# A gated attention and pooling decoder layer on eight cores: merge panels from whole fp32 to split products, with a ring of rounded parts, GpSimd remainders and a last panel in pieces

## The chip, the cores and the metric

The program runs on the eight cores of one Trainium2 chip, cores 0 to 3 on one die and 4 to 7 on the other. The time is the device time of the slowest core in microseconds; the median of three runs stands for a kernel. The engines of a core are TensorE (PE, its weight loads apart as PEld), VectorE (DVE), ScalarE (ACT), GpSimd (POOL) and SyncE (SP), which issues the loads. All times below are of core 2, the slowest in the profiled execution.

## The reference

One layer over 1024 tokens of width 1024, then a last norm:

```python
h = rmsnorm(x, norm1_g[l])
proj = h @ w_in[l]                       # q, k/v of three branches, gates, pooling input u, merge
merge = sigmoid(proj[..., o_merge:]).reshape(B, S, N_MIXERS, D_MODEL)
a = nsa_attention(q, ...) @ w_attn_proj[l]       # compressed, selected and window branches
b = pool_mixer(u_pool, ...) @ w_pool_proj[l]     # trailing means over 2, 4, 8, 16 tokens
x = x + (merge[..., 0, :] * a + merge[..., 1, :] * b) @ w_out[l]
h = rmsnorm(x, norm2_g[l])
x = x + square(relu(h @ w_ff1[l])) @ w_ff2[l]    # 1024 -> 4096 -> 1024
return rmsnorm(x, final_g)
```

There are 8 query heads of 64 in 2 groups of 4, and each group has its own keys and values. "Merge" is 2048 columns of the input projection: with 512 columns a panel these are the four merge panels of this case.

## The kernel before, in words

Each core computes 128 of the 1024 tokens (its own) and the keys and values of all tokens that these need. The weights of its own tokens' projections, of mixers, output projection and feed-forward stream from memory as panels of 512 KB quarters. A quarter is 128 x 1024 fp32 and holds two k tiles of 512 columns. `ORDER` lists all quarters in the order of use. SP loads them into five raw places, one panel each (`raw_slot`); `load_quarter` (L463) waits for the first merge panel until the query panel's quarter is used, for merge panels 1 to 3 until the values are done, and from the mixers on until TensorE has used the quarter five panels earlier.

Products run on rounded numbers. ScalarE makes the rounded part of a quarter (`split_hi`, L543, tile `w_hi`, eight places of a quarter each), VectorE the remainder over the raw quarter in its raw place (`split_lo`, L378, tile `w_lo`), and TensorE adds three products (`three`, L1166 to L1168): rounded by rounded, rounded by remainder, remainder by rounded. Every rounded part waits until the quarter that had its place is used (`wait_hi_free`). Three panels are an exception. Merge panels 1 to 3 (`whole`, PM + 1 to PM + 3) are multiplied in fp32 as they arrive, L1404, by `own_f`, the fp32 tokens that VectorE adds up from their two parts at L994.

The stages around the change are these. Group 0 of the heads: selected scores (L878), then window scores (L869), each with a softmax of which ScalarE does the exponential (L640) and VectorE mask, shift and scaling (L914); beside them GpSimd computes the trailing means (L529 to L538) and TensorE the first merge panel. Then the pooling product with its two parts `yh` and `yl` (L1029), and a loop of fourteen turns: TensorE turns a block of probabilities (L1435), ScalarE rounds it to `pth` (L543), VectorE makes the remainder `ptl` (L953), TensorE multiplies both by the values (L1447, L1448). The same follows for group 1, whose selected scores are computed within the loop of group 0. Merge quarters stand between these pieces on TensorE (`merge_quarter`). Behind the second loop come the two mixer panels (PAB, PAB + 1) with `yh`, `yl` and the attention's output, the output projection, and sixteen feed-forward panels. The last panel is a down panel: 512 columns over four k tiles, then the other 512; for each half VectorE adds the residual (x, L1149) and multiplies the gain (L1152), ScalarE squares and sums (L759), and after the root both scale a half of y (L1160, L765), which SP stores.

The order is written out by hand. Each engine has its own program of straight code and loops; in the two loops a table of turn numbers says behind which `pth` ScalarE rounds a quarter, and behind which `ptl` VectorE makes a remainder. Nothing is scheduled by a planner, and engines wait for each other by counting semaphores: `hi_done` counts rounded parts, `lo_done` remainders, `pan_mm` quarters used.

Of the kernel before, what the change touches and what calls it, by code (L numbers as in the profile page):

```python
# [86 lines left out]
def whole(n):  # L87

    return PM < n < PAB


SPLIT = [q for q in ORDER if not whole(q[0])]


def split_count(n, j):
    return SPLIT.index((n, j)) + 1


def build_program(nc):
# [25 lines left out]
    with ctx:  # L125
# [53 lines left out]
        def hi_at(n, j):  # L179

            if n <= PU:
                return j
            if n == PM:
                return (4, 5, 6, 0)[j]
            return (4 + j) if (n - PAB) % 2 else (1, 2, 3, 0)[j]
# [41 lines left out]
        sum3, _ = place("sum3", [P, 2])  # L227
# [13 lines left out]
        own_f = at("own_f", [P, KT, P], U[7] + 3 * UNIT // 4)  # L241
# [33 lines left out]
        x2 = at("x2", [P, 2, HALF], U[2])  # L275
        y_out = at("y_out", [P, 2, HALF], U[2] + 4096)
        sq_junk = at("sq_junk", [P, 2, HALF], RSTD_ROW_AT)

# [13 lines left out]
        own_hi_done, own_lo_done, own_f_done = sem("own_hi_done"), sem("own_lo_done"), sem("own_f_done")  # L292
        hi_done, lo_done = sem("hi_done"), sem("lo_done")
# [51 lines left out]
        def wait_hi_free(eng, n, j):  # L345

            if n == PQ:
                if j < 2:
                    eng.wait_ge(ka_mm, 4)
                else:  # L350
                    eng.wait_ge(kw_mm, 2 * (j - 1))
            elif n == PU:
                wait_quarter_free(eng, PQ, j)
            elif n == PM:
                if j < 3:
                    eng.wait_ge(v_mm, TT - FAR)
                else:
                    wait_quarter_free(eng, PU, 0)
            elif n == PAB:
                if j < 3:  # L360
                    wait_quarter_free(eng, PU, j + 1)
                else:
                    wait_quarter_free(eng, PM, 3)
            elif n == PAB + 1:
                wait_quarter_free(eng, PM if j < 3 else PM + 3, j)
            elif n > PAB + 1:
                wait_quarter_free(eng, n - 2, j)
# [7 lines left out]
        def split_lo(eng, n, j):  # L375
# [3 lines left out]
                              ALU.subtract).then_inc(lo_done, 1)  # L379
# [55 lines left out]
        def turn_bank(B):  # L435
            return ps[:, TURN_BANKS[B % TURN_BUFS]]

# [6 lines left out]
        def _(sp):  # L444
# [60 lines left out]
            for h in range(2):  # L505
                sp.wait_ge(y_done[h], 1)
                sp.dma_start(out[:, h * HALF:(h + 1) * HALF], y_out[:, h]).then_inc(out_st, 16)
# [3 lines left out]
        def _(pool):  # L511
# [26 lines left out]
            pool.tensor_tensor(pooled[:], pooled[:], u[:, :, HALO:], ALU.subtract).then_inc(pooled_done, 1)  # L538

        @block.scalar  # L540
        def _(act):
# [138 lines left out]
            for r in range(GR):  # L680
# [7 lines left out]
            mixers = ORDER[ORDER.index((PAB, 0)):ORDER.index((PO, 0))]  # L688
            for i in range(NB):
# [5 lines left out]
                if i in (2, 4, 5, 6):  # L695
                    q = (2, 4, 5, 6).index(i)
                    split_mine(mixers[q:q + 1])
            split_mine(mixers[4:5])
            out_half(0)
            win_exponentials(4)  # L700
            win_exponentials(5)
            win_exponentials(6)
            gates_tanh(2)
            win_exponentials(7)
            for i in range(NB):
# [3 lines left out]
                if i in (1, 3, 6):  # L709
                    q = 5 + (1, 3, 6).index(i)  # L710
# [46 lines left out]
            for h in range(2):  # L757
                act.wait_ge(x2_done, h + 1)
                nc.scalar.activation(sq_junk[:, h], x2[:, h], ACT.Square, accum_out=sum3[:, h:h + 1]).then_inc(sum3_done, 1)  # L759
            act.wait_ge(sum3_done, 2)  # L760
            act.wait_ge(sum3_first, 1)
            nc.scalar.activation(rms3[:], sum3[:, 1:2], ACT.Sqrt, scale=1.0 / D, bias=sum3[:, 0:1]).then_inc(rms3_done, 1)
# [901 lines left out]
```

## Time and profile before

| what | us |
|---|---|
| time, median of three runs (lowest, highest) | 303.1 (301.99, 303.18) |
| the profiled execution's own time | 303.42 |
| span of its slowest core, core 2 | 301.6 |
| spans of all cores | 297.0 to 301.6 |
| busy: TensorE, VectorE, ScalarE, GpSimd | 284.5, 237.2, 188.7, 8.8 |
| 92 rounded parts on ScalarE, mean 1.056 | 93.5 of busy time |
| 92 remainders on VectorE, mean 1.221 | 108.6 of busy time |
| fp32 merge products, 48 of 512 columns | 22.4 of busy time |

The span runs from the first instruction of a core to its last; the time of an execution is longer by what lies around it, here 1.8 us. Busy times of one engine add up within a row only: the engines work beside each other, so that shares of the span say who has little left, not who sets the end. That is read from the stages, in windows, and from the chain of waits.

### The profile page before, as it was taken

The page shows a single profiled execution, that of the slowest core. Times are in us where ns is not written, and L with a number is a line of the kernel's source. Part 1 is how long each engine was busy: PE and PEld are TensorE (multiplying, and loading weights), DVE is VectorE, ACT ScalarE, POOL GpSimd, SP SyncE. Part 2 cuts the span into 40 slices and gives each one's busy share as a digit, 9 for nine tenths or more (in the row PEclk, how much of TensorE's full clock was granted, in tenths as well). Part 3 has the DMA queues.
Part 4 walks back from the last instruction along what each step waited for, and adds up shares of the span by engine and source line. Part 5 has one row for each costly group of instructions (what it writes and reads, how often), then busy time and mean ns, then how long its engine had stood idle before and what let it go on. Part 6 is the DMA issues. An engine that isn't in the chain of part 4 may idle for free.

```text
span 301.6 us, 3923 instructions; the slowest of 8 cores (297.0 to 301.6 us)
## 1 busy us (share of the span) xinstructions
PE 284.5 (94%) x1397; PEld 225.1 (75%) x1397; DVE 237.2 (79%) x365; ACT 188.7 (63%) x290; POOL 8.8 (3%) x16
## 2 busy tenths in 40 slices
PE   8999999999998978997999899999999999989992
PEld 8767987989997855684566687786788888767771
DVE  0589844997548896997869657988998988689983
ACT  3888621545456447777485485784976868478933
POOL 0000000000000190000000000000000000000000
PEclk9999959999999999999999999999999999999998
DMA  6999970069408999930497069999999999999301
GB/s 127 314 234 302 315 246 13 1 158 288 148 2 191 291 260 324 338 129 3 125 278 223 2 146 252 338 277 293 333 306 316 325 318 328 334 310 364 149 2 70
DMA packets 19826, 66.17 MB, mean 219 GB/s; under 512 B 2592, under 2 KB 2784, under 8 KB 19680
## 3 DMA queue, kind: packets, MB, share of 16 engines
q1 hardware_dynamic: 19808, 65.93, 72.0%
q8 instruction: 11, 0.18, 0.2%
q14 instruction: 7, 0.06, 0.1%
HBM read 65.40 MB, written 0.52 MB: 219 GB/s over the span
## 4 chain that ended last, share of the span: by engine, by line
PE 54%; DVE 23%; DMA 11%; ACT 4%; issue 4%; SPq 2%; ACTq 0%; DVEq 0%
PE ps L1166 12%; PE ps L1168 12%; PE ps L1167 12%; DVE w_lo L378 9%; DMA w_raw<-w_panels 7%; PE ps L1404 5%; DMA w_ka_raw<-w_k 4%; DVE ptl L953 3%; DVE prob L878 2%; PE ps L1435 2%; DVE prob L914 1%; PE ps L1187 1%; PE ps L1276 1%; DVE prob L869 1%; SPq L450 1%
## 5 line engine op out<-in xcount | busy, mean ns | idle before, releaser
L378 DVE TENSOR_TENSOR w_lo<-w_raw,w_hi 128x1024 fp32r<-128x1024 f32 x92 | 108.6, 1221 | 3.1 <-ACT w_hi L543 2.8
L543 ACT ACTIVATE w_hi<-w_raw 128x1024 fp32r<-128x1024 f32 x92 | 93.5, 1056 | 14.8 <-DMA w_raw<-w_panels 10.2
L1166 PE MATMUL ps<-w_hi,x1Th 128*128 128x512 f32 x64 | 26.4, 413 | 2.0 <-DVE w_lo L378 1.8
L640 ACT ACTIVATE prob<-prob,shift 128x1024 f32<-128x1024 f32 (+2 forms) x24 | 18.5, 770 | 15.6 <-DVE shift L894 8.3
L1166 PE MATMUL ps<-w_hi,hTh 128*128 128x512 f32 x64 | 25.6, 400 | 0.3 <-DVE hTl L1123 0.3
L1168 PE MATMUL ps<-w_hi,x1Tl 128*128 128x512 f32 x64 | 25.4, 396 | 0.0
L1167 PE MATMUL ps<-w_lo,x1Th 128*128 128x512 f32 x64 | 25.3, 395 | 0.0
L1168 PE MATMUL ps<-w_hi,hTl 128*128 128x512 f32 x64 | 25.2, 394 | 0.0
L1167 PE MATMUL ps<-w_lo,hTh 128*128 128x512 f32 x64 | 25.1, 392 | 0.0
L543 ACT ACTIVATE pth<-ps 128x512 fp32r<-128x512 f32 (+1 forms) x28 | 16.5, 598 | 12.0 <-PE ps L1435 11.6
L1404 PE MATMUL ps<-w_raw,own_f 128*128 128x512 f32 x48 | 22.4, 596 | 1.0 <-DVE top L869 1.0
L953 DVE TENSOR_TENSOR ptl<-ps,pth 128x512 fp32r<-128x512 f32 (+1 forms) x28 | 18.7, 684 | 3.9 <-ACT pth L543 3.9
L1435 PEld LDWEIGHTS ps<-ident_sb,prob 128*128 128x128 f32 (+1 forms) x112 | 13.5, 138 | 7.2 <-issue 4.7
L1435 PE MATMUL ps<-ident_sb,prob 128*128 128x128 f32 (+1 forms) x112 | 16.7, 273 | 0.6 <-ACT tz L662 0.6
L1166 PEld LDWEIGHTS ps<-w_hi,x1Th 128*128 128x128 f32 x64 | 12.0, 188 | 6.0 <-DVE w_lo L378 2.8
L783 DVE SCALAR_TENSOR_TENSOR x_lo<-x_raw,cols_sb,x_hi 128x1024 fp32r<-128x1024 f32 (+1 forms) x9 | 10.5, 1171 | 5.7 <-ACT sq L562 5.6
L1404 PEld LDWEIGHTS ps<-w_raw,own_f 128*128 128x128 f32 x48 | 8.6, 189 | 8.5 <-issue 6.5
L1166 PEld LDWEIGHTS ps<-w_hi,hTh 128*128 128x128 f32 x64 | 12.0, 188 | 3.9 <-DVE hTl L1123 1.0
L1168 PEld LDWEIGHTS ps<-w_hi,x1Tl 128*128 128x128 f32 x64 | 12.1, 188 | 2.9
L1168 PEld LDWEIGHTS ps<-w_hi,hTl 128*128 128x128 f32 x64 | 12.0, 188 | 2.9
L1167 PEld LDWEIGHTS ps<-w_lo,hTh 128*128 128x128 f32 x64 | 12.0, 188 | 2.6
L1167 PEld LDWEIGHTS ps<-w_lo,x1Th 128*128 128x128 f32 x64 | 12.1, 189 | 2.4
(216 smaller groups left out, 606.5 us busy)
## 6 DMA issues: line engine op xcount, KB each, us to landing
w_raw<-w_panels SPq DMA_DIRECT2D x104, 512.0 KB, 17.3
x_raw<-x_t SPq DMA_DIRECT2D x7, 512.0 KB, 10.6
w_v_raw<-w_v SPq DMA_DIRECT2D x4, 280.0 KB, 14.0
w_ka_raw<-w_k SPq DMA_DIRECT2D x4, 256.0 KB, 11.2
w_kb_raw<-w_k SPq DMA_DIRECT2D x4, 256.0 KB, 17.3
w<-w SPq DMA_DIRECT2D x1, 1024.0 KB, 13.7
mask_sb<-mask SPq DMA_DIRECT2D x1, 608.0 KB, 15.0
x_raw<-x_t SPq DMA_DIRECT2D x2, 256.0 KB, 6.2
```

The source lines that it names most:

```text
L378: eng.tensor_tensor(lo_of(n)[:, j], raw_of(n)[:, j], hi_of(n)[:, hi_at(n, j)].bitcast(F32), ALU.subtract).then_inc(lo_done, 1)
L450: sp.dma_start(x_raw[:, k, tokens], x_t[:, k, tokens]).then_inc(x_ld[i], 16)
L543: return nc.scalar.activation(dst, src, ACT.Copy)
L640: return nc.scalar.activation(row, row, ACT.Exp, scale=slope(h), bias=shift[:, h, branch:branch + 1], accum_out=esum[:, h, branch:branch + 1])
L783: dve.scalar_tensor_tensor(x_lo[:, k, tokens], x_raw[:, k, tokens], cols[:, C_G1 + k:C_G1 + k + 1], x_hi[:, k, tokens].bitcast(F32), ALU.m ...
L878: dve.tensor_tensor_reduce(out=prob[:, h % GR, 0:S].rearrange("p (b n) -> p b n", b=2), in0=slc_banks(h), in1=mask[:, MASK_SLC:MASK_SLC + ...
L953: dve.tensor_tensor(ptl_parts[B % TURN_BUFS][0:n], turn_bank(B)[0:n], pth[0:n, B % TURN_BUFS].bitcast(F32), ALU.subtract).then_inc(pt_lo, 1)
L1166: nc.tensor.matmul(dst, a_hi, b_hi, start=first, stop=False, skip_group_check=True)
L1167: nc.tensor.matmul(dst, a_hi, b_lo, start=False, stop=False, skip_group_check=True)
L1168: return nc.tensor.matmul(dst, a_lo, b_hi, start=False, stop=last, skip_group_check=True)
L1404: last = nc.tensor.matmul(merge_bank(m), own_f[:, k], pan(raw_of(PM + m), PM + m, j, s), start=k == 0, stop=k == KT - 1, skip_group_check= ...
L1435: last = nc.tensor.transpose(turn_bank(B)[0:n, r * P:(r + 1) * P], prob[:, r, col:col + n], ident[:])
```

## The change

All four merge panels are split like every other panel (`SPLIT = ORDER`): ScalarE rounds twelve more quarters, and TensorE computes the merge with the three products; `own_f` goes. The rounded parts from the first merge quarter on go round the eight places in the order of use, and each waits for the quarter eight places earlier. VectorE makes the twelve new remainders, and four of the eight mixer remainders (`MIX_ORDER[4:]`: quarters 2 and 3 of both mixer panels) go to GpSimd, with a semaphore of its own. ScalarE and VectorE get new places for these instructions. The last down panel is computed in three pieces of columns (0 to 512, 512 to 768, 768 to 1024) in three banks; the second half's sum so far is added to the residual early, and y is scaled and stored as 640 and 384 columns.

```diff
-def whole(n):
-
-    return PM < n < PAB
-
-
-SPLIT = [q for q in ORDER if not whole(q[0])]
+SPLIT = ORDER
+FIRST_RING = ORDER.index((PM, 0))
...
+def lo_engine(n, j):
+
+    return "pool" if (n, j) in [(PAB + h, i) for h, i in MIX_ORDER[4:]] else "vector"
...
         def hi_at(n, j):
...
+            return j if n <= PU else (4 + ORDER.index((n, j)) - FIRST_RING) % 8
...
+            elif n >= PM:
+                turn = ORDER.index((n, j)) - FIRST_RING
+                if turn < 4:
                     eng.wait_ge(v_mm, TT - FAR)
+                elif turn < 8:
+                    wait_quarter_free(eng, PU, turn - 4)
                 else:
+                    wait_quarter_free(eng, *ORDER[FIRST_RING + turn - 8])
...
             pool.tensor_tensor(pooled[:], pooled[:], u[:, :, HALO:], ALU.subtract).then_inc(pooled_done, 1)
+
+            for h, j in MIX_ORDER[4:]:
+                split_lo(pool, PAB + h, j)
...
             out_half(0)
+            split_mine(panel(PM + 2)[3:])
+            split_mine(panel(PM + 3)[:1])
             win_exponentials(4)
...
-                if i in (1, 3, 6):
-                    q = 5 + (1, 3, 6).index(i)
+                if i in (0, 1, 2, 3, 5, 6, 7, 8):
+                    q = (0, 1, 2, 3, 5, 6, 7, 8).index(i)
                     split_mine(mixers[q:q + 1])
...
-            dve.tensor_tensor(own_f[:], own[:, :, 0, HALO:].bitcast(F32), own[:, :, 1, HALO:].bitcast(F32),
-                              ALU.add).then_inc(own_f_done, 1)
...
+                if r in (1, 2):
+                    los(panel(PM + 1)[r - 1:r])
...
             slc_weights(1)
+            los(panel(PM + 2)[3:])
             win_masked(4)
...
-                if m == 0:
-                    own_quarter(merge_bank(m), PM + m, j)
-                    return
...
+                own_quarter(merge_bank(m), PM + m, j)
...
+            dve.scalar_tensor_tensor(x1[:, 1], ps[:, 7], inv2[:], x1[:, 1], ALU.mult, ALU.add).then_inc(inv2_step, 1)
+            for i, cut in enumerate(LAST_CUTS):
+                dve.wait_ge(inv2_step, 4)
+                dve.wait_ge(pan_mm, quarter_mm(N_PAN - 1, i))
+                dve.scalar_tensor_tensor(x2[:, cut], last_bank(i), inv2[:], x1[:].rearrange("p h n -> p (h n)")[:, cut],
+                                         ALU.mult, ALU.add).then_inc(x2_done, 1)
...
+            def last_down():
...
+                for i, cut in enumerate(LAST_CUTS):
+                    h, w = cut.start // HALF, slice(cut.start % HALF, cut.start % HALF + cut.stop - cut.start)
+                    for k in range(4):
+                        wait_quarter(n, k)
+                        last = three(last_bank(i), hTh[:, j % 2, k], hTl[:, j % 2, k], pan(hi_of(n), n, hi_at(n, k), h, w),
+                                     pan(lo_of(n), n, k, h, w), i > 0 and k == 0, k == 3)
```

Three places show how the instructions stand. In the rows `ptl` is the remainder of a turned block in one of three buffers, `prob` scores or probabilities, and `w_lo` over `w_raw` a weight remainder; the numbers of the raw places are `w_lo_71` and `w_lo_72` for the two mixer panels, `w_lo_74` for merge panel 2 and `w_lo_75` for merge panel 3.

VectorE, from the last two turns of group 0 to the first window score of group 1 (640 and 64 columns of one head), before:

```order
L378 TENSOR_TENSOR w_lo_72<-w_raw_67,w_hi 128x1024
L953 TENSOR_TENSOR ptl_124<-ps,pth 64x512
L905 RECIPROCAL weight<-esum 128x4
L907 TENSOR_TENSOR weight<-weight,gates 128x4
L869 ISA prob,top<-ps,mask_sb 128x640
L869 ISA top 128x1
L869 ISA prob,top<-ps,mask_sb 128x64
```

The same place after:

```order
L378 TENSOR_TENSOR w_lo_74<-w_raw_69,w_hi 128x1024
L973 TENSOR_TENSOR ptl_123<-ps,pth 64x512
L925 RECIPROCAL weight<-esum 128x4
L927 TENSOR_TENSOR weight<-weight,gates 128x4
L378 TENSOR_TENSOR w_lo_74<-w_raw_69,w_hi 128x1024
L889 ISA prob,top<-ps,mask_sb 128x640
L889 ISA top 128x1
L889 ISA prob,top<-ps,mask_sb 128x64
```

The remainder ahead of the last `ptl` is one of merge panel 2 instead of a mixer panel, and the fourth remainder of merge panel 2 stands between the weights and the first window score.

VectorE, between the last scaling of group 1's window scores (128x1024) and the third turn of its loop, before:

```order
L914 TENSOR_SCALAR prob<-prob,weight 128x1024
L953 TENSOR_TENSOR ptl_125<-ps,pth 128x512
L966 TENSOR_TENSOR oTl<-att,oTh 128x256
L953 TENSOR_TENSOR ptl_123<-ps,pth 128x512
L905 RECIPROCAL weight<-esum 128x4x2
L907 TENSOR_TENSOR weight<-weight,gates 128x4x2
L378 TENSOR_TENSOR w_lo_71<-w_raw_66,w_hi 128x1024
L953 TENSOR_TENSOR ptl_124<-ps,pth 128x512
```

The same place after:

```order
L934 TENSOR_SCALAR prob<-prob,weight 128x1024
L378 TENSOR_TENSOR w_lo_75<-w_raw_70,w_hi 128x1024
L973 TENSOR_TENSOR ptl_124<-ps,pth 128x512
L986 TENSOR_TENSOR oTl<-att,oTh 128x256
L378 TENSOR_TENSOR w_lo_75<-w_raw_70,w_hi 128x1024
L973 TENSOR_TENSOR ptl_122<-ps,pth 128x512
L925 RECIPROCAL weight<-esum 128x4x2
L927 TENSOR_TENSOR weight<-weight,gates 128x4x2
L378 TENSOR_TENSOR w_lo_71<-w_raw_66,w_hi 128x1024
L973 TENSOR_TENSOR ptl_123<-ps,pth 128x512
```

Two remainders of merge panel 3 stand ahead of the first and the second `ptl`; the remainder ahead of the third, a mixer remainder in both, was that of the fifth mixer quarter and is now that of the first.

GpSimd, the end of its program, behind the trailing means, before:

```order
L537 TENSOR_TENSOR pooled<-win_b,inv_count_sb 128x128
L538 TENSOR_TENSOR pooled<-pooled,u 128x512
L125 UNCONDITIONAL_BRANCH
```

The same place after:

```order
L542 TENSOR_TENSOR pooled<-win_b,inv_count_sb 128x128
L543 TENSOR_TENSOR pooled<-pooled,u 128x512
L378 TENSOR_TENSOR w_lo_71<-w_raw_66,w_hi 128x1024 x2
L378 TENSOR_TENSOR w_lo_72<-w_raw_67,w_hi 128x1024 x2
L131 UNCONDITIONAL_BRANCH
```

Two remainders of each mixer panel now end GpSimd's program; nothing else stands behind the pooling.

## Rows read from the trace of the kernel before

**Rows 1.** Windows: start:end, length, busy and count by engine, PEclk, DMA share, GB/s

```profile
118.20:141.40 23.20, 21.41 (x104) 14.64 (x102) 22.49 (x46) 17.54 (x29) 0.00 (x0) 1.00 0.52 174
141.40:152.90 11.50, 11.50 (x38) 6.30 (x38) 7.95 (x26) 5.91 (x17) 0.00 (x0) 1.00 0.50 125
152.90:172.70 19.80, 18.90 (x98) 12.76 (x96) 16.48 (x29) 11.44 (x20) 0.00 (x0) 1.00 0.55 168
172.70:296.00 123.30, 119.99 (x529) 93.84 (x528) 104.96 (x116) 87.97 (x109) 0.00 (x0) 1.00 0.85 269
...
38.00:42.00 4.00, 4.00 (x12) 3.32 (x12) 2.91 (x5) 2.16 (x3) 0.00 (x0) 0.50 0.90 267
```

**Rows 2.** Chain (start, us, what) at a whole merge panel; TensorE's timeline at split ones

```profile
143.03 3.45 PE ps L1404 x8
...
102.43 0.40 PE L1166 MATMUL ps<-w_hi,own 128*128 128x512 f32 x1
105.00 0.40 PE L1168 MATMUL ps<-w_hi,own 128*128 128x512 f32 x1
```

**Rows 3.** Timeline (start, us, engine, line): scores and turns of group 0

```profile
87.78 1.21 DVE L994 TENSOR_TENSOR own_f<-own 128x1024 f32<-128x1024 f32 x1
92.75 0.73 PE L1365 MATMUL ps<-kS,qh 128*128 128x512 f32 x2 [1.01 <-DVE vS L1007]
118.24 1.13 DVE L1029 SCALAR_TENSOR_TENSOR yl<-ps,cols_sb,yh 128x128 fp32r<-128x128 f32 x4 [2.27 <-ACT yh L686]
138.90 1.22 DVE L378 TENSOR_TENSOR w_lo<-w_raw,w_hi 128x1024 fp32r<-128x1024 f32 x1
140.03 0.68 DVE L953 TENSOR_TENSOR ptl<-ps,pth 64x512 fp32r<-64x512 f32 x1
```

**Rows 4.** Costliest groups: busy, mean ns, idle before and its releaser

```profile
L543 ACT ACTIVATE w_hi<-w_raw 128x1024 fp32r<-128x1024 f32 x92 | 93.5, 1056 | 14.8 <-DMA w_raw<-w_panels 10.2
```

**Rows 5.** Timeline at group 1's scores; VectorE's waits (total, times, longest) 112 to 173

```profile
141.52 0.60 ACT L543 ACTIVATE o_low<-ps 64x512 f32<-64x512 f32 x1 [0.74 <-PE ps L1448]
142.52 0.82 DVE L869 CUSTOM_DVE_ANT_0 prob<-ps,mask_sb 128x640 f32<-128x640 f32 x1 [1.53 <-PE ps L1379]
154.12 0.69 DVE L953 TENSOR_TENSOR ptl<-ps,pth 128x512 fp32r<-128x512 f32 x1 [2.57 <-ACT pth L543]
...
DVE ptl L953 <- ACT pth L543: 3.9, 4, 2.6
DVE prob L869 <- PE ps L1379: 2.4, 3, 1.5
```

**Rows 6.** Timeline: first turn of group 1, ptl 7 and 8, first mixer product

```profile
152.86 1.04 PE L1435 MATMUL ps<-ident_sb,prob 128*128 128x128 f32 x8
165.50 1.28 DVE L953 TENSOR_TENSOR ptl<-ps,pth 128x512 fp32r<-128x512 f32 x2
172.69 0.49 PE L1166 MATMUL ps<-w_hi,yh 128*128 128x512 f32 x1
```

**Rows 7.** Timeline: GpSimd's pooling and VectorE beside it

```profile
105.14 1.14 POOL L530 TENSOR_TENSOR win_a<-u 128x572 f32<-128x572 f32 x1
111.95 1.59 POOL L538 TENSOR_TENSOR pooled<-pooled,u 128x512 f32<-128x512 f32 x1
...
105.81 1.55 DVE L378 TENSOR_TENSOR w_lo<-w_raw,w_hi 128x1024 fp32r<-128x1024 f32 x1
111.46 0.96 DVE L914 TENSOR_SCALAR prob<-prob,weight 128x1024 f32<-128x1024 f32 x1
```

**Rows 8.** Timeline: products of 256 columns; the tail on VectorE and ScalarE

```profile
83.80 0.28 PE L1168 MATMUL ps<-w_v_hi,x_lo 128*128 128x256 f32 x1
84.16 0.28 PE L1168 MATMUL ps<-w_v_hi,x_lo 128*128 128x256 f32 x1
...
295.93 0.75 DVE L1149 SCALAR_TENSOR_TENSOR x<-ps,inv,x 128x512 f32<-128x512 f32 x1 [0.99 <-PE ps L1168]
297.99 0.72 ACT L765 ACTIVATE y_out<-y_out,rms 128x512 f32<-128x512 f32 x1 [0.23 <-DVE rms L1157]
```

More of the change, by code:

```diff
@@ L436, in turn_bank, with last_bank @@
             return ps[:, TURN_BANKS[B % TURN_BUFS]]
+        def last_bank(i):
+            return ps[:, (6, 0, 1)[i], 0:LAST_CUTS[i].stop - LAST_CUTS[i].start]
         def slope(h):
@@ L679, in _ @@
             slc_exponentials(3)
-            for r in range(GR):
+            split_mine(panel(PM + 1)[:1])
+            win_exponentials(0)
+            split_mine(panel(PM + 1)[1:2])
+            for r in range(1, GR):
                 win_exponentials(r)
@@ L687, in _ @@
                                      scale=cols[:, C_PSC + g:C_PSC + g + 1]).then_inc(y_hi_done, 1)
-            mixers = ORDER[ORDER.index((PAB, 0)):ORDER.index((PO, 0))]
+            split_mine(panel(PM + 1)[2:3])
             for i in range(NB):
@@ L704, in _ @@
             win_exponentials(7)
+            split_mine(panel(PM + 3)[3:])
+            mixers = ORDER[ORDER.index((PAB, 0)):ORDER.index((PO, 0))]
             for i in range(NB):
@@ L1030, in _ @@
                                          yh[:, g].bitcast(F32), ALU.mult, ALU.subtract).then_inc(y_lo_done, 1)
-            mixers = ORDER[ORDER.index((PAB, 0)):ORDER.index((PO, 0))]
+            los(panel(PM + 1)[2:3])
             for i in range(NB):
                 probs_lo(0, i)
+                if i == 0:
+                    los(panel(PM + 1)[3:])
                 if i == 1:
@@ L1039, in _ @@
                     slc_masked(i - 3)
-                if i in (3, 5, 6, 12):
-                    q = (3, 5, 6, 12).index(i)
-                    los(mixers[q:q + 1])
+                if i in (6, 11, 12):
+                    q = (6, 11, 12).index(i)
+                    los(panel(PM + 2)[q:q + 1])
             slc_weights(1)
+            los(panel(PM + 2)[3:])
             win_masked(4)
@@ L1048, in _ @@
             scaled(5, SLC, 0, S, slc_ready)
+            los(panel(PM + 3)[:1])
             win_masked(6)
             scaled(6, SLC, 0, S, slc_ready)
+            los(panel(PM + 3)[1:2])
             win_masked(7)
             scaled(7, SLC, 0, S, slc_ready)
+            los(panel(PM + 3)[2:3])
+            mixers = ORDER[ORDER.index((PAB, 0)):ORDER.index((PO, 0))]
             for i in range(NB):
@@ L1056, in _ @@
                     out_lo(0)
+                    los(panel(PM + 3)[3:])
                 if i == 1:
@@ L1396, in merge_quarter @@
                         pe.wait_ge(pt_lo, NB)
-                if m == 0:
-                    own_quarter(merge_bank(m), PM + m, j)
-                    return
-                pe.wait_ge(own_f_done, 1)
-                wait_raw(pe, PM + m, j)
-                for s in range(2):
-                    k = 2 * j + s
-                    last = nc.tensor.matmul(merge_bank(m), own_f[:, k], pan(raw_of(PM + m), PM + m, j, s), start=k == 0,
-                                            stop=k == KT - 1, skip_group_check=True)
-                last.then_inc(pan_mm, 1)
+                own_quarter(merge_bank(m), PM + m, j)
             pe.wait_ge(v_lo_done, v_count(TT - FAR))
@@ L1579, in _ @@
             down(FJ - 2, by_rows(range(2, 4)))
-            down(FJ - 1, [(h, k) for h in range(2) for k in range(4)])
+            last_down()
 def core_constants(core):
```

104 lines of the change are left out of this document (51 added, 53 removed).

## The prediction

> **What bounds the kernel now.** I read the table of windows by stage first, then the chain of waits, then the timelines of the engines inside the stages that the change touches. The reader is to see in the windows that the bound changes hands. From 118.2 to 141.4 us (the fourteen turns of head group 0) VectorE is busy 22.49 of 23.2 us; from 141.4 to 152.9 (the scores of group 1) TensorE is busy 11.50 of 11.5 and VectorE only 7.95; from 152.9 to 172.7 (the turns of group 1) both are nearly full, 18.90 and 16.48 of 19.8; and from 172.7 to 296.0, where mixers, output projection and the feed-forward run, TensorE is busy 119.99 of 123.3 [rows 1]. In that last stretch every panel load waits for TensorE to use up the panel five places earlier, so the stream of loads starts with the mixers: whatever moves the first mixer product moves the end by the same amount. So I work out when that product starts (172.69 now [rows 6]), and then the tail.
>
> **The change part by part.** An fp32 quarter of a merge panel takes half of the chain's 3.45 us, 1.72 us [rows 2]. Three rounded products for each of two k tiles take six steps of 0.234 us (eleven steps between 102.43 and 105.00 [rows 2]), 1.40 us. Twelve quarters are changed, so TensorE saves 12 x 0.32 = 3.8 us. For that ScalarE makes twelve more rounded parts (1.06 us each [rows 4]) and VectorE twelve more remainders, four of the old ones going to GpSimd: eight more on VectorE, 1.13 us each (138.90 to the next start at 140.03 [rows 3]), 9.0 us, less the sum own_f. The 3.8 us are a gain only where TensorE ends last. Four steps follow the instructions to the first mixer product.
>
> Step A, own_f goes. It costs 1.21 us on VectorE at 87.78, and the scores wait 1.01 us for VectorE at 92.75 [rows 3]. All of stage 90 to 112 then runs 1.0 us earlier.
>
> Step B, group 0. Remainders 0 and 1 of panel 1 fall between the window scores. The first merge product now waits for remainder 0, which VectorE can only start at about 112.4, so it begins at 113.6, about where it does now; pooling product and yh come behind it, so the 2.27 us that VectorE waits for yh [rows 3] shrink by the two remainders, and the 1.0 us of step A is used up but for 0.2. Behind yl two more remainders stand ahead of the first two ptl (2 x 1.13 = 2.3). The loop holds three instead of four (-1.1). ScalarE now rounds a quarter ahead of some pth, and TensorE waits on a remainder between turns: at turns 4 and 6 VectorE waits some 0.35 and 0.9 us (1.2). Together -0.2 + 2.3 - 1.1 + 1.2 = +2.2; following the starts one by one gives +2.0, which I take. The last ptl starts at 142.0 instead of 140.03. Bounds: 0 if the waits are covered and the gain of A stays, +3.4 if three remainders net add in full.
>
> Step C, scores of group 1. VectorE's remainder 3 of panel 2 stands ahead of the first window score, and needs its rounded part, which ScalarE makes only behind o_low. o_low starts 1.49 us after the last ptl (140.03 to 141.52 [rows 3, 5]), so at 143.5; with its 0.60 and the rounding's 1.06 (less some 0.1 by which starts overlap) the rounded part is there at 145.0 and the remainder at 146.15, against 142.52 for that score now: +3.6. Queued behind it are all scores and scalings, and for them wait ScalarE's exponentials and the turns. From 142.52 to the end of the last scaling (151.55, 2.57 ahead of 154.12) VectorE spends 9.03 us, of which 0.88 are waits for TensorE (2.4 less 1.53 [rows 5]): 8.15 of work, and two more remainders make 10.4. The last scaling ends at 156.55 and the first turn starts at 156.65 instead of 152.86: +3.8. TensorE saves five quarters here, 1.6 us, but it now waits. Cover gone: VectorE's 1.53 and 2.57 us of waiting [rows 5] had hidden nothing that is still free.
>
> Step D, turns of group 1. The first pth stands behind the last exponentials and one more rounding (1.0), so the first ptl starts at 158.65 instead of 154.12. Up to ptl 7 there are five remainders where three stood; less 0.4 of waiting now, +1.7, and ptl 7 ends at 172.4 instead of 166.1 (it starts at 165.50 [rows 6]). After it none is left where one stood, and turn, pth, ptl and product pass each other at TensorE's pace for 6.0 us. The mixers start at 178.4: +5.7. Bounds from steps B to D: +3 (B at 0, and half of the wait for o_low) and +8.
>
> Step E, the shared access of GpSimd and VectorE. The trace has no remainder on GpSimd, but it has GpSimd's pooling beside VectorE [rows 7]. A remainder that came at 105.81 took 1.55 instead of 1.22 us while GpSimd's instruction ran until 106.28 (105.14 + 1.14): it ends 1.08 after that. A scaling at 111.46 took 0.96 instead of 0.75, and GpSimd's 512-element instruction of 111.95 took 1.59. So whichever comes second stands until the first has ended. From the end of that scaling (112.42) to 113.54 GpSimd needed 1.12 us for 512 elements, so I estimate 2.2 us for 1024. In the new loop GpSimd's four remainders begin at about 166.5, with the rounding of mixer quarter 4, just behind VectorE's second mixer remainder. VectorE then still has two pairs of window scalings and two remainders before ptl 7, each of which reads SBUF alone; ptl reads PSUM and passes. The four waits come to 1.65, about 1.6, 2.2 and about 1.6 us: 7.0 us. Lower bound: each of four instructions loses 0.33, the excess seen on the remainder, 1.3 us. Upper bound: four whole instructions, 8.8. I take 7.0, since the rows fit waiting for the end of the other instruction, and not a fixed loss. The four results are ready some 13 us before the fifth mixer quarter wants them, so GpSimd's own speed costs nothing; nothing is queued behind them there, and SP's order of loads is the old one.
>
> The Trainium skill (SBUF — State Buffer, section Who interferes with whom) states that such a VectorE instruction and a GpSimd instruction that reads SBUF take one port pair in turn, the second blocked until the first has finished. By that rule step E would be the 7.0 us, by the largest excess in the rows alone 1.3; the coincidence at 106.28 agrees with the rule.
>
> Step F, the tail. Now x2 of 512 columns starts at 295.93, the last scaling of y at 297.99 lasts 0.72 [rows 8]. The last panel's second half comes in two parts of 256 columns; three such products take 0.36 us (83.80 to 84.16 [rows 8]), so 24 take 2.9 us, as twelve of 0.234 do (2.8). x2 and the square then work on 256 columns (about 0.3 less each); 384 columns of y take 0.54 instead of 0.72; two more small instructions and one wait between them give some of it back. I take -0.6, between 0 and -1.0. The early sum of x1 runs behind the last remainder, while TensorE still multiplies; without that cover it would cost 0.7.
>
> The ring changes which earlier quarter a rounding waits for, by at most two places in quarters that TensorE has long used, so 0.
>
> Sum: 5.7 + 7.0 - 0.6 = +12.1 us, on the profiled execution's 303.4 us (span 301.6 and 1.8 around it): 315.5. That execution lies 0.3 above the median of 303.1, so 315.
>
> **The rivals.** First, slower by less: no long wait on the shared access. Then step E is its lower bound, 5.7 + 1.3 - 0.6 = +6.4, 309.5. For it: no GpSimd instruction in the trace is as long, and if GpSimd came later than VectorE's last two remainders they would not meet. Against it: both waits in rows 7 end with the other's end.
>
> Second, faster: TensorE stays the bound in group 1. VectorE waits there 2.4 + 3.9 us [rows 5], and 2.27 ahead of yl, 8.6 us in all, into which the net 7.9 us could be laid. Then TensorE's 3.8, own_f's 1.0 and the tail's 0.6 are gained: -5.4, but group 0 is VectorE's already and keeps some 2 of it: 300. It decides at the first turn of group 1: if VectorE's last scaling ends before 152.9 - 1.6 = 151.3, this rival holds. For it speaks TensorE's 11.50 of 11.5. Against it: the waits are not where the remainders stand, as step C shows.
>
> Third, the clock. With TensorE waiting for VectorE through some 25 us, the granted clock may fall. In this trace it fell to 0.50 (1.2 of 2.4 GHz) from 38 to 42 us, behind a stretch of products of one column [rows 1]; it stayed at 1.00 from 118 to 172. Four to eight us at that level take 2 to 4 us more: 318.
>
> **How the numbers follow.** Forecast 0.57, with its own range 312 to 318; small loss on the shared access 0.22; clock 0.14; faster 0.07. The range reaches from 306 (steps B to D at +3, step E small) to 320 (E at its upper bound, or the clock); it leaves out the faster case and little above. A change under 0.5% can't be told from none here. Faster by over 0.5% has 0.06 (some of the second rival would end near 303), within 0.5% 0.04, slower 0.90.
>
> **What would show it.** In the new profile: the first score of group 1 wanting TensorE at once, but VectorE starting it near 146 with a wait on ScalarE's rounding ahead; the first turn of group 1 near 156.6; GpSimd's four remainders of 2.2 us or more each, and VectorE's window scalings and last two mixer remainders stretched by 1.6 to 2.2 us beside them; the first mixer product near 185; from it to the last product 123 us as now; and from the last product to the end 0.6 less. I am wrong in step E if those VectorE instructions keep 0.7 and 1.2 us, in steps C and D if the first turn comes before 154, and in the whole if the stretch behind the mixers does not keep its length.

## The result and the profile after

The changed kernel takes 317.6 us (median of ten runs, 316.3 to 318.06) against 303.35 of the kernel before: ratio 1.046, interval 1.044 to 1.049. The forecast was 315. On another chip the ratio was 1.046 again (1.038 to 1.055). The profiled execution took 318.0, with 316.2 of span on core 6. In some of the chip runs below one die or both ran at a lower clock; the ratios leave those executions out, and where no ratio is given a run is read by its stages up to the first mixer product.

Part 1 and two groups of the page after (busy time, share of the span, instructions; then busy, mean ns, idle before and its releaser):

```profile
PE 289.6 (92%) x1433; PEld 237.1 (75%) x1433; DVE 251.2 (79%) x376; ACT 199.8 (63%) x304; POOL 19.3 (6%) x20
...
L378 DVE TENSOR_TENSOR w_lo<-w_raw,w_hi 128x1024 fp32r<-128x1024 f32 x100 | 118.2, 1221 | 4.0 <-ACT w_hi L551 3.7
L551 ACT ACTIVATE w_hi<-w_raw 128x1024 fp32r<-128x1024 f32 x104 | 105.3, 1055 | 12.0 <-DMA w_raw<-w_panels 10.3
```

VectorE has eight remainders more and ScalarE twelve rounded parts, at the same price each as in [rows 3, 4]. TensorE, which was to save 3.8 us, is busy for 5.1 us longer (on the slowest core of either profile). The windows of core 2, the core of [rows 1], say why (columns as there; the first four are the stages of [rows 1], the last three lie inside them):

```profile
117.40:143.20 25.80, 21.61 (x112) 16.19 (x110) 23.65 (x47) 17.47 (x28) 0.00 (x0) 0.96 0.41 128
143.20:156.40 13.20, 12.05 (x47) 9.57 (x46) 11.19 (x30) 9.49 (x19) 0.00 (x0) 0.83 0.51 132
156.40:185.50 29.10, 22.55 (x102) 16.65 (x102) 24.26 (x31) 17.14 (x28) 9.49 (x4) 0.82 0.30 103
185.57:308.80 123.23, 119.71 (x541) 94.66 (x540) 106.02 (x118) 87.64 (x111) 0.00 (x0) 1.00 0.85 269
...
112.00:117.00 5.00, 5.00 (x19) 4.42 (x19) 2.94 (x8) 2.60 (x9) 0.00 (x0) 0.50 0.94 299
141.00:147.50 6.50, 5.60 (x15) 4.06 (x15) 3.77 (x11) 2.63 (x4) 0.00 (x0) 0.50 0.00 1
172.00:181.00 9.00, 7.36 (x23) 5.29 (x24) 7.49 (x9) 2.74 (x4) 4.04 (x2) 0.50 0.01 2
```

The turns of group 0 are 2.6 us longer, the scores of group 1 1.7, the turns of group 1 9.3, and the stretch behind the mixers is the old 123.2. VectorE is now the fuller engine in the third stage, and for three stretches TensorE's granted clock is 0.50 (1.2 of 2.4 GHz), where the same stages in [rows 1] had 1.00 throughout.

The cores start these stages up to 3 us apart, so from here on events are counted from an instruction that both kernels share ahead of the change, VectorE's scaling of the far values (L1010, 81.62 on core 2). Medians over eight cores, from the timelines (over the cores the first mixer product lies at 88.9 to 89.0 before, and at 101.4 to 104.0 after):

| us behind the scaling of the far values | before | after | later by | forecast |
|---|---|---|---|---|
| first window score of group 0 | 23.5 | 22.4 | -1.1 | -1.0 (A) |
| last `ptl` of group 0 | 56.3 | 58.8 | +2.5 | +2.0 (B) |
| first window score of group 1 | 58.8 | 63.6 | +4.8 | +3.6 (C) |
| first turn of group 1 | 69.1 | 73.8 | +4.7 | +3.8 (C) |
| first `ptl` of group 1 | 70.4 | 75.9 | +5.5 | +4.5 (D) |
| first mixer product | 88.9 | 102.9 | +13.9 | +12.7 (D, E) |
| end of the span, behind the start of the last product | 6.15 | 5.69 | -0.46 | -0.6 (F) |

VectorE's timeline on core 2, at step C and at step E:

```profile
141.38 0.67 DVE L973 TENSOR_TENSOR ptl<-ps,pth 64x512 fp32r<-64x512 f32 x1
145.01 1.23 DVE L378 TENSOR_TENSOR w_lo<-w_raw,w_hi 128x1024 fp32r<-128x1024 f32 x1 [2.67 <-ACT w_hi L551]
146.15 0.82 DVE L889 CUSTOM_DVE_ANT_0 prob<-ps,mask_sb 128x640 f32<-128x640 f32 x1
...
166.91 4.49 DVE L934 TENSOR_SCALAR prob<-prob,weight 128x640 f32<-128x640 f32 x2
171.32 0.68 DVE L973 TENSOR_TENSOR ptl<-ps,pth 128x512 fp32r<-128x512 f32 x1
171.92 2.26 DVE L934 TENSOR_SCALAR prob<-prob,weight 128x640 f32<-128x640 f32 x2
174.10 1.21 DVE L378 TENSOR_TENSOR w_lo<-w_raw,w_hi 128x1024 fp32r<-128x1024 f32 x1
175.84 1.21 DVE L378 TENSOR_TENSOR w_lo<-w_raw,w_hi 128x1024 fp32r<-128x1024 f32 x1
```

GpSimd's timeline on the same core:

```profile
166.43 7.24 POOL L378 TENSOR_TENSOR w_lo<-w_raw,w_hi 128x1024 fp32r<-128x1024 f32 x3 [56.15 <-ACT w_hi L551]
177.01 2.37 POOL L378 TENSOR_TENSOR w_lo<-w_raw,w_hi 128x1024 fp32r<-128x1024 f32 x1 [3.35 <-ACT w_hi L551]
```

A pair of window scalings that took 0.71 us takes 4.49, the next 2.26: 5.3 us too much, and the same on all eight cores, while three GpSimd instructions of 2.4 us run. The two remainders keep 1.21. The `ptl` at 171.32, which reads PSUM, keeps 0.68 beside GpSimd. And TensorE's timeline, where it waits:

```profile
111.58 0.77 PE L1202 MATMUL ps<-w_hi,own 128*128 128x512 f32 x1 [2.51 <-DVE w_lo L378]
172.05 0.79 PE L1474 MATMUL ps<-pth,vS 128*128 128x512 f32 x1 [3.84 <-DVE ptl L973]
185.57 0.50 PE L1202 MATMUL ps<-w_hi,yh 128*128 128x512 f32 x1
308.72 0.28 PE L1204 MATMUL ps<-w_hi,hTl 128*128 128x256 f32 x1
```

### The profile page after: what moved, and what is told of

Read it like the earlier page. It is cut to its first block, busy times and chain, and to the rows that moved or that the text cites. A ratio compares the mean times of both kernels' runs of the same rounds, so it can differ in the third digit from the quotient of the medians.

```text
span 316.2 us, 4031 instructions; the slowest of 8 cores (310.8 to 316.2 us)
## 1 busy us (share of the span) xinstructions
PE 289.6 (92%) x1433; PEld 237.1 (75%) x1433; DVE 251.2 (79%) x376; ACT 199.8 (63%) x304; POOL 19.3 (6%) x20
## 4 chain that ended last, share of the span: by engine, by line
PE 54%; DVE 26%; DMA 10%; ACT 5%; issue 4%; SPq 1%; ACTq 0%; DVEq 0%
PE ps L1202 13%; PE ps L1204 12%; PE ps L1203 12%; DVE w_lo L378 8%; DMA w_raw<-w_panels 7%; DVE prob L934 4%; DVE ptl L973 4%; DMA x_raw<-x_t 3%; DVE prob L889 2%; DVE prob L898 2%; PE ps L1223 1%; PE ps L1474 1%; PE ps L1462 1%; PE ps L1301 1%; PE ps L1248 1%
## 5 line engine op out<-in xcount | busy, mean ns | idle before, releaser
L378 DVE TENSOR_TENSOR w_lo<-w_raw,w_hi 128x1024 fp32r<-128x1024 f32 x100 | 118.2, 1221 | 4.0 <-ACT w_hi L551 3.7
L551 ACT ACTIVATE w_hi<-w_raw 128x1024 fp32r<-128x1024 f32 x104 | 105.3, 1055 | 12.0 <-DMA w_raw<-w_panels 10.3
L1202 PE MATMUL ps<-w_hi,hTh 128*128 128x512 f32 (+1 forms) x68 | 26.2, 385 | 0.3 <-DVE hTl L1149 0.3
L551 ACT ACTIVATE pth<-ps 128x512 fp32r<-128x512 f32 (+1 forms) x28 | 16.6, 597 | 15.3 <-PE ps L1462 14.9
L1203 PE MATMUL ps<-w_lo,hTh 128*128 128x512 f32 (+1 forms) x68 | 25.8, 380 | 0.0
L1204 PE MATMUL ps<-w_hi,hTl 128*128 128x512 f32 (+1 forms) x68 | 25.8, 379 | 0.0
L1462 PE MATMUL ps<-ident_sb,prob 128*128 128x128 f32 (+1 forms) x112 | 18.5, 295 | 2.2 <-DVE prob L934 2.1
L1462 PEld LDWEIGHTS ps<-ident_sb,prob 128*128 128x128 f32 (+1 forms) x112 | 15.1, 152 | 7.0 <-DVE prob L934 3.6
L1202 PE MATMUL ps<-w_hi,own 128*128 128x512 f32 x40 | 16.7, 417 | 2.5 <-DVE w_lo L378 2.5
L934 DVE TENSOR_SCALAR prob<-prob,weight 128x1024 f32<-128x1024 f32 (+2 forms) x24 | 17.5, 755 | 0.0
L1203 PE MATMUL ps<-w_lo,own 128*128 128x512 f32 x40 | 16.2, 404 | 0.0
L1204 PE MATMUL ps<-w_hi,own 128*128 128x512 f32 x40 | 16.1, 403 | 0.0
L1202 PEld LDWEIGHTS ps<-w_hi,hTh 128*128 128x128 f32 x68 | 12.8, 188 | 3.6 <-DVE hTl L1149 0.8
L1204 PEld LDWEIGHTS ps<-w_hi,hTl 128*128 128x128 f32 x68 | 12.8, 188 | 2.7
L1203 PEld LDWEIGHTS ps<-w_lo,hTh 128*128 128x128 f32 x68 | 12.8, 188 | 2.5
## 6 DMA issues: line engine op xcount, KB each, us to landing
mask_sb<-mask SPq DMA_DIRECT2D x1, 608.0 KB, 15.7
```

Source lines behind the costliest of these rows:

```text
L378: eng.tensor_tensor(lo_of(n)[:, j], raw_of(n)[:, j], hi_of(n)[:, hi_at(n, j)].bitcast(F32), ALU.subtract).then_inc(lo_done[lo_engine(n, j) ...
L551: return nc.scalar.activation(dst, src, ACT.Copy)
L934: dve.tensor_scalar(row, row, weight[:, h, branch:branch + 1], None, ALU.mult).then_inc(done, 1)
L1202: nc.tensor.matmul(dst, a_hi, b_hi, start=first, stop=False, skip_group_check=True)
L1203: nc.tensor.matmul(dst, a_hi, b_lo, start=False, stop=False, skip_group_check=True)
L1204: return nc.tensor.matmul(dst, a_lo, b_hi, start=False, stop=last, skip_group_check=True)
```

## The experiments

**GpSimd's remainders late.** The same instructions, but GpSimd starts when VectorE has made the fourth mixer remainder:

```diff
+            h, j = MIX_ORDER[3]
+            pool.wait_ge(lo_done["vector"], lo_count(PAB + h, j))
             for h, j in MIX_ORDER[4:]:
                 split_lo(pool, PAB + h, j)
```

> The changed kernel, but GpSimd waits with its four remainders until VectorE has made the fourth mixer remainder, so that no scaling and no VectorE remainder stands beside them; all instructions are the same. Theory P (GpSimd and VectorE stand for each other): the two stretched pairs of scalings (4.49 and 2.26 us on core 2) go back to 0.71 each, 5.3 us, and with TensorE waiting less its clock stays up, some 2 us more: 310 (308.5 to 311.5), GpSimd's remainders still 2.4 us each. Theory V (VectorE has eight remainders more, whatever GpSimd does): 317.6 within 1.

VectorE's last two pairs of scalings on core 1, and GpSimd:

```profile
166.41 0.71 DVE L936 TENSOR_SCALAR prob<-prob,weight 128x640 f32<-128x640 f32 x2
167.63 0.71 DVE L936 TENSOR_SCALAR prob<-prob,weight 128x640 f32<-128x640 f32 x2
```

```profile
171.28 9.41 POOL L378 TENSOR_TENSOR w_lo<-w_raw,w_hi 128x1024 fp32r<-128x1024 f32 x4 [61.49 <-DVE w_lo L378]
```

Both pairs are back at 0.71 and the mixers start 96.5 us behind the far values instead of 102.9: 6.4 us, by one wait on an engine that is otherwise idle. From the loop's first window scaling to the mixers it is 15.0 us on four cores (15.7 on the other four, at a granted clock of 0.81), against 14.9 before and 22.0 in the changed kernel (median of its sixteen cores in two executions). Theory V falls; step E with what hangs on it is worth 6.4 at the mixers and 7.0 within the loop (7.3 were expected).

**GpSimd's remainders in halves**, two instructions of 512 columns each:

```diff
+                for c in (slice(0, HALF), slice(HALF, 2 * HALF)):
+                    last = pool.tensor_tensor(lo_of(n)[:, j, c], raw_of(n)[:, j, c], hi_of(n)[:, hi_at(n, j), c].bitcast(F32),
+                                              ALU.subtract)
```

> The changed kernel with each of GpSimd's four remainders in two instructions of 512 columns. Theory P (who comes second stands until the other's instruction has ended): a scaling waits 1.2 us at most, so the first stretched pair (4.49 us) takes 3.1 or less; more instructions collide, and the sum of the stretches stays at 4 to 6 us. Theory S (the two engines share a rate): the first pair keeps 4 us or more.

VectorE on core 1:

```profile
168.86 2.33 DVE L939 TENSOR_SCALAR prob<-prob,weight 128x640 f32<-128x640 f32 x2
171.71 2.19 DVE L939 TENSOR_SCALAR prob<-prob,weight 128x640 f32<-128x640 f32 x2
173.82 1.21 DVE L378 TENSOR_TENSOR w_lo<-w_raw,w_hi 128x1024 fp32r<-128x1024 f32 x1
175.55 1.69 DVE L378 TENSOR_TENSOR w_lo<-w_raw,w_hi 128x1024 fp32r<-128x1024 f32 x1
```

The first pair falls from 4.49 to 2.33, as theory P says, and a remainder is hit too (1.69). The stretches add up to 3.6 us (1.62, 1.48, 0.48), less than the 4 to 6 expected. The ratio is 1.040 (1.032 to 1.049), and the mixers start 2.0 us earlier than in the changed kernel. GpSimd stands too: its eight halves take 1.27 us at least, but the two that start beside VectorE's two remainders take up to 2.35. So the wait goes by instruction, and whoever comes second stands until the other's has ended.

**All remainders on VectorE.** `lo_engine` returns "vector" always; VectorE makes the last four behind turns 8 to 11 of group 1.

> The changed kernel, but VectorE makes GpSimd's four remainders too, behind turns 8 to 11 of group 1. Theory P: the stretched scalings' 5.3 us and some 2 us of low clock go; four remainders of 1.13 are 4.5 us, of which some 2.4 lie beside TensorE's turns: 312.4 (311 to 314). Theory V: 4.5 us more work on the engine that ends last: 320 to 322.

The mixers start at 99.4 instead of 102.9, 3.5 earlier (4.5 on the two cores whose granted clock was 1.00 through the loop), not 5.2. From the first window scaling of the loop to the mixers it takes 18.0 us (17.9 on these two cores) against 22.0 in the changed kernel and 15.0 with GpSimd late. So the four remainders cost 3.0 us on VectorE instead of the 2.1 worked out, which is still less than GpSimd's help costs.

**The last four mixer remainders on GpSimd in the kernel before**, nothing else:

```diff
-                if i in (1, 3, 6, 8):
-                    q = 4 + (1, 3, 6, 8).index(i)
-                    los(mixers[q:q + 1])
```

> The kernel before with the last four mixer remainders on GpSimd as soon as their rounded parts are there, nothing else. Theory P: GpSimd's first one stands beside the first scaling of group 1 (143.6) and two more beside pairs of window scalings (157 to 162); these scalings wait 1 to 2.4 us each, some 4 us in all, of which the four remainders that VectorE loses and its waits pay 3 to 4: first mixer product 0.5 earlier to 1.5 later, 302.5 to 304.5. Theory V: VectorE gets 4.5 us of slack and TensorE sets the pace: 302.4, and no scaling over 0.8 us.

VectorE on core 2, and GpSimd beside it:

```profile
156.13 3.63 DVE L928 TENSOR_SCALAR prob<-prob,weight 128x640 f32<-128x640 f32 x2
```

```profile
154.64 2.41 POOL L389 TENSOR_TENSOR w_lo<-w_raw,w_hi 128x1024 fp32r<-128x1024 f32 x1 [12.67 <-ACT w_hi L557]
157.34 2.36 POOL L389 TENSOR_TENSOR w_lo<-w_raw,w_hi 128x1024 fp32r<-128x1024 f32 x1 [0.30 <-ACT w_hi L557]
```

VectorE has 4.5 us less to do, yet on cores 2 and 3 the mixers start 0.65 us later than before (89.6), on core 4 2.3 later, where the clock fell ahead of the scores, and on core 5 0.8 earlier. One pair is hit, by two GpSimd instructions, for 2.9 us; GpSimd's first came at 139.57, ahead of the scores, and met no scaling. On core 5 two scalings waited for GpSimd as well, 2.2 us in all, which is less than the work saved. Its time, 302.4 in one execution against 301.6 to 302.2 of the kernel before beside it, can't tell the two theories apart; the stretched pair does. The mechanism is not a property of the split merge panels.

**The last rounding of merge panel 2 early**, behind the ninth turn of group 0:

```diff
-                if i in (3, 6, 11):
-                    q = (3, 6, 11).index(i)
+                if i in (3, 6, 8, 11):
+                    q = (3, 6, 8, 11).index(i)
                     split_mine(panel(PM + 2)[q:q + 1])
             out_half(0)
-            split_mine(panel(PM + 2)[3:])
```

> The changed kernel, but ScalarE rounds the last quarter of merge panel 2 behind the ninth turn of group 0 (index 8) and no longer behind o_low; VectorE's order is unchanged. Theory C (the first window score of group 1 stands behind a remainder that waits 2.67 us for that rounding): the remainder follows the weights at once, the wait shrinks to the one for TensorE's scores, and 1.5 to 2.6 us go: 315.5 (315 to 316.2). Theory V (VectorE's load alone): within 0.5 of 317.6.

VectorE on core 0:

```profile
142.74 1.23 DVE L378 TENSOR_TENSOR w_lo<-w_raw,w_hi 128x1024 fp32r<-128x1024 f32 x1
145.36 0.82 DVE L888 CUSTOM_DVE_ANT_0 prob<-ps,mask_sb 128x640 f32<-128x640 f32 x1 [1.40 <-PE ps L1414]
```

The wait of 2.67 us for the rounding is gone, and behind it stands one of 1.40 for TensorE's scores: the first head's four products run from 143.62 to 145.2, at a granted clock of 0.50. From the last `ptl` of group 0 to the first turn it is 14.0 us on cores 0 to 3, against 15.05 in the changed kernel and 12.8 before: 1.0 gained, not 1.5 to 2.6. Theory C is right on what waited first, but the scores, run at the low clock, stand right behind it.

**TensorE kept busy where it waits for `ptl` 5 and 6 of group 1**:

```diff
+                if (g, i) in ((1, 5), (1, 6)):
+                    pe.wait_ge(win_top, 2 * HEADS)
+                    for _ in range(FILL[i]):
+                        nc.tensor.matmul(ps[:, 0], yh[:, 0], yh[:].rearrange("p k t -> p (k t)"), start=True, stop=True)
```

> The changed kernel with 15 and 3 products more on TensorE, into a bank that nobody reads, where it waits for ptl 5 and ptl 6 of group 1 (3.84 and 0.62 us). Theory K (the fall of the granted clock to 0.50 from 172 to 181 us costs time of its own): the clock stays at 1.00 there, turns 9 to 11 take 0.9 instead of 1.7 us each, and 1.5 to 2.5 us go: 315.6. Without it (VectorE sets the pace there anyway): 317.6 to 318.

Windows of core 1 (PEclk is the third column from the end):

```profile
168.00:172.00 4.00, 3.53 (x15) 2.32 (x13) 4.00 (x4) 1.46 (x3) 3.91 (x3) 1.00 0.00 0
172.00:174.00 2.00, 0.55 (x5) 0.48 (x5) 2.00 (x3) 0.00 (x0) 0.95 (x1) 0.96 0.00 0
174.00:176.00 2.00, 2.00 (x7) 1.49 (x6) 2.00 (x3) 1.54 (x2) 0.00 (x0) 0.50 0.00 0
176.00:178.00 2.00, 2.00 (x11) 1.64 (x10) 1.53 (x3) 0.60 (x1) 1.96 (x1) 0.69 0.00 0
178.00:180.00 2.00, 2.00 (x16) 1.74 (x15) 1.55 (x3) 1.20 (x3) 0.57 (x1) 1.00 0.00 0
```

On core 1 the fillers did not hold the clock, which fell after the next wait of 1.45 us, but the low stretch shrank from nine us to less than four. From the first scaling of the loop to the mixers it takes 20.6 us on cores 0 and 1, which had come there at 1.00, against 22.0 in the changed kernel. That median alone proves little, since the changed kernel's sixteen cores spread from 20.8 to 22.3 with the same 5.3 us of stretched scalings: ten lie at 22.0 to 22.3, and six, on which the low stretch was shorter, at 20.8 to 21.1. Cores 4 and 5 with the fillers give the better measure. They came to the loop at 0.81, but after 2.5 us of it the clock was 1.00 and stayed there, and they took 20.8: 15.0 and the 5.8 us by which their scalings were stretched. So 15.0 + 5.3 = 20.3 is the changed kernel's loop at full clock, and the low clock costs it 0.5 to 2.0 us, 1.7 at the median.

**Both cures at once**, GpSimd late and the rounding early.

> The changed kernel with GpSimd's remainders late and the last rounding of merge panel 2 early, both at once. If steps C and E are separate, their gains add: the first mixer product comes 95.4 us behind the far values (102.9 in the changed kernel, less 6.4 and 1.0), ratio 1.020 (1.016 to 1.023). If the later wait only takes the place of the earlier one: 96.4 and more, 1.023 or above.

The mixers start at 94.7 (95.4 expected), 8.2 earlier than in the changed kernel: by the stages the two gains add. The ratio is 1.024 (1.019 to 1.030), beyond the 1.023 expected and where the rival had put it. The clock can account for this: it fell to 0.50 in the last loop on cores 4, 5 and 7, which took 16.6 us from the first window scaling to the mixers instead of 15.0 and started them at 96.2 to 97.1, and the time is that of the slowest core. Some 6 us at the mixers are left.

**Without the remainders of merge panels 1 to 3**, GpSimd late:

```diff
+    if PM < n < PAB:
+        return "none"
     return "pool" if (n, j) in [(PAB + h, i) for h, i in MIX_ORDER[4:]] else "vector"
...
+                    second = pan(hi_of(n), n, hi_at(n, j), s) if lo_engine(n, j) == "none" else pan(lo_of(n), n, j, s)
```

> The changed kernel with GpSimd's remainders late, and without the twelve remainders of merge panels 1 to 3: the second product of these quarters multiplies the rounded part a second time, so TensorE's, ScalarE's and the loads' work is unchanged and that part of the merge is not the reference's. It asks whether TensorE's 3.8 us are there to be had. Theory P (VectorE's remainders hide them): VectorE loses 13.6 us, group 0 falls to TensorE's pace and the first mixer product comes 4 to 7 us before the 88.9 us behind the far values that the kernel before takes: 297 (295 to 299). Rival (three products save nothing, or ScalarE's twelve roundings hold the turns up): 302 to 304.

VectorE's waits on core 2 from 143 to 168 (total, times, longest), its first `ptl` of group 1 in the timeline, and the same window of core 0 and of core 2:

```profile
DVE ptl L977 <- ACT pth L555: 4.8, 6, 2.8
```

```profile
148.03 0.69 DVE L977 TENSOR_TENSOR ptl<-ps,pth 128x512 fp32r<-128x512 f32 x1 [2.75 <-ACT pth L555]
```

```profile
162.00:164.00 2.00, 2.00 (x9) 1.50 (x8) 0.63 (x3) 0.60 (x1) 2.00 (x2) 0.50 0.00 0
162.00:164.00 2.00, 2.00 (x15) 1.64 (x14) 1.30 (x3) 0.91 (x2) 2.00 (x2) 1.00 0.00 0
```

The ratio is 0.995 (0.991 to 0.999), 1.5 us and not 6. The first turn of group 1 comes at 65.9 instead of 69.1, so TensorE's saving does arrive there. But the mixers start at 88.4 (median), only 0.5 earlier than before. The loop of group 1 gives 2.7 back, for two reasons. From the first turn to the first window scaling it takes 6.6 us instead of 5.0: ScalarE now rounds eight mixer quarters and one of merge panel 3 between its `pth`, is busy 17.02 of the 21.57 us from first turn to mixers on core 2, and VectorE waits for it (read from the timelines; no run takes these roundings away). And on cores 0, 3, 4 and 6 the clock falls to 0.50 within the loop, as the windows show for core 0: from the first window scaling to the mixers they take 16.6 us, the four others, at 1.00, 15.0. The instructions are the same, so this fall costs 1.6 us. With the clock up the mixers start at 87.4 to 87.9, with it down at 89.0 to 89.1. So even with twelve remainders for nothing the split panels gain 1.5 us at most at the mixers; with them the start is 8.0 us later (96.5). The rival in the expectation, and its second reason, was the better one.

**The last panel in pieces alone**, on the kernel before.

> The kernel before with the last panel in three pieces alone. Step F: from the last product to the end 5.5 instead of 6.1 us, ratio 0.998 (0.997 to 1.000). Rival: two products and a sum more and one wait more give it back, 1.000.

The ratio is 0.9988 (0.9958 to 1.0018), which can't be told from none; from the last product's start to the end it is 5.67 to 5.70 us in the timelines of the eight cores instead of 6.12 to 6.26.

**A version that beats both.** Whole merge panels, the last panel in pieces, GpSimd's four remainders behind the last window scaling, and VectorE's first four mixer remainders out of the loop of group 0, three of them where it had waited in [rows 5] and one behind the first `ptl`. ScalarE's roundings move along:

```diff
+            pool.wait_ge(win_ready, 2 * HEADS)
...
-                if i in (3, 5, 6, 12):
-                    q = (3, 5, 6, 12).index(i)
-                    los(mixers[q:q + 1])
             slc_weights(1)
+            los(mixers[:1])
...
             scaled(7, SLC, 0, S, slc_ready)
+            los(mixers[1:3])
...
                     out_lo(0)
+                    los(mixers[3:4])
```

> The kernel before (merge panels 1 to 3 whole) with the last panel in pieces, GpSimd making the last four mixer remainders once all window scalings of group 1 are done, and VectorE's first four mixer remainders out of the loop of group 0: one behind the weights of group 1, two behind its last scaling, where VectorE waited 1.53 and 2.57 us, one behind ptl 0. Theory P: the loop of group 0 loses 4.5 us of VectorE and falls to TensorE's 21.4 of 23.2 us, the loop of group 1 loses up to 0.9, the tail 0.6; no scaling is stretched: 300.2 (299.2 to 301.5), ratio 0.990. Theory V': the loops are bound by the hand-over between the engines, not by VectorE's load: only the tail gains, 302.7, ratio 0.998.

Windows of core 2 by the stages of [rows 1], and VectorE's and GpSimd's timelines:

```profile
117.00:139.20 22.20, 21.43 (x105) 14.87 (x104) 18.43 (x43) 14.24 (x25) 0.00 (x0) 1.00 0.45 155
139.20:150.30 11.10, 11.10 (x36) 5.96 (x35) 10.27 (x29) 8.36 (x20) 0.00 (x0) 1.00 0.61 177
150.30:169.60 19.30, 18.96 (x98) 12.80 (x96) 14.48 (x27) 12.32 (x21) 9.03 (x4) 1.00 0.49 144
```

```profile
148.92 2.35 DVE L393 TENSOR_TENSOR w_lo<-w_raw,w_hi 128x1024 fp32r<-128x1024 f32 x2
151.57 0.69 DVE L979 TENSOR_TENSOR ptl<-ps,pth 128x512 fp32r<-128x512 f32 x1 [0.30 <-ACT pth L567]
```

```profile
160.57 9.41 POOL L393 TENSOR_TENSOR w_lo<-w_raw,w_hi 128x1024 fp32r<-128x1024 f32 x4 [48.27 <-DVE prob L940]
```

The ratio to the kernel before is 0.992 (0.990 to 0.995): 1.85 us earlier at the mixers (87.1 against 88.9), and the tail's 0.45. The wait of 2.57 us ahead of the first `ptl` is down to 0.30, at the same work on TensorE, which is now the fullest engine in all three stages.

## Why the prediction came out, point by point

The direction, the place and the size hold: 315 in 312 to 318, measured 317.6. Not every step does, and that the total lies within the range is in part luck, as two errors of opposite sign nearly cancel.

**A** holds to 0.1 us and **F** to 0.15. **B**, +2.0, measured +2.5, and the clock makes the difference. On core 5, where the granted clock stayed at 1.00 up to the last `ptl`, it is +2.2, and the wait for `yh` 1.14 us. On core 2 it is +3.5: after a wait of 2.51 us for remainder 0 TensorE ran the merge quarter and the pooling product at 0.50, and the wait for `yh`, which was to shrink by two remainders, is 2.42 us instead of 2.27. **C** holds in its mechanism: the remainder ahead of the first window score waits for a rounding behind o_low, and the first turn is late by about that. Measured +4.7 instead of +3.8, of which 0.5 is B's, and 0.5 comes from `o_low`, 2.0 us behind the last `ptl` instead of 1.49, behind products at half clock. **D** holds: without E, 1.9 us more were worked out from the first turn to the mixers (5.7 less 3.8); with GpSimd late it is 21.87 us on four cores against 19.84 before, 2.0 more.

**E is the step that failed in its parts.** GpSimd started at 166.43, as worked out (166.5), and stood for VectorE by whole instructions. But the forecast counted four waits of one GpSimd instruction each, two at pairs of scalings and two at remainders, 7.0 us. In fact both instructions of the first pair waited, each for one of GpSimd's; the second pair waited for the third; the fourth, whose rounding ScalarE made late (3.35 us of waiting), met nothing that waits. The remainders were not hit. VectorE lost 5.3 us.

**The clock is the step that was left out of the sum.** The third rival, 318 at a chance of 0.14, had the right engine, and it happened beside the forecast, not in its place. The clock fell in three stretches, one of them in group 0, where the rival did not look. Its price is about 1.7 us at the median in the last loop (the fillers' cores 4 and 5; 1.6 for the shorter fall without the remainders). In the scores of group 1 it is the second thing that waits, behind the rounding (shown by the early rounding). In group 0 no run removes it, but the changed kernel's own cores spread by it: the last `ptl` comes 58.5 us behind the far values on core 5, at 1.00, and 59.8 on cores 2 and 4, where the fall came earliest. That each fall follows from TensorE's waiting is likely, but not shown: core 5 had the same wait of 2.51 us, and its clock stayed. E's 1.7 us too much covers about what the clock costs in the last loop, so the total came closer than its parts.

**The rivals.** "Slower by less", 309.5, needed waits of 0.33 us; they were 1.5 and 3.8. "Faster", 300, was to hold if VectorE's last scaling ended before 151.3; on core 2, which ran 2.1 us ahead, it ended at 156.4. What the change cost at the first mixer product can be read from three runs: +13.9 = 6.4 (GpSimd early instead of late) + 8.0 (twelve remainders on VectorE) - 0.5 (what is left of TensorE's saving, the going of own_f and the new order of mixers). These are medians with the clock's falls in them, which differ from core to core, so that each term is good to about 1 us.

The Trainium skill (SBUF — State Buffer, section Who interferes with whom) states that the engine that issues first keeps the shared port pair for its whole instruction and the other stands until its end. The halves agree: with instructions of half the length the first pair's stretch fell from 3.78 to 1.62 us. The same section of the Trainium skill states that a VectorE instruction with at most one input in SBUF, outside the two-port modes, does not contend; the trace agrees, as `ptl`, with one input in PSUM, kept 0.68 us at 171.32.

## What to carry to other kernels

Before an idle GpSimd is given VectorE's work, list the VectorE instructions that stand beside it and read SBUF alone, as the scalings and remainders here: each can wait for a whole GpSimd instruction, so a helper's instruction of 2.4 us can cost more than the 1.13 us that it takes over, unless it is started by a semaphore where VectorE reads PSUM. An operation saved on an engine is worth its time only where that engine ends last; look first for the waits into which work can be moved at no price, as here the 2.57 us ahead of the first `ptl` of group 1. And a stage in which TensorE waits for another engine is to be priced twice, for the wait and for the slower clock that may follow it.

## What was not expected of the hardware

The granted clock fell to 0.50 behind waits of 1 to 4 us: 2.51 us ahead of the merge quarter on core 2, and 3.84 in its last loop. Ahead of that last fall TensorE was busy for 0.21 of the four us from 168 to 172, and the clock stayed low until 181, through 4 us (176 to 180) in which TensorE was busy without a break. On core 1, with the fillers, TensorE was busy for 3.53 of these four us, and the clock fell all the same, two us later, for less than half as long. Cores with the same instructions and the same waits differ: without the remainders, four of the eight fell in the last loop, behind waits of 1.08 and 0.56 us on core 0, and four did not. A remainder of 128x1024 took GpSimd 2.37 to 2.41 us, a little over the 2.2 estimated from its 512-element instruction.
